# Token-major projections with 512 moving columns, and down weights in 8 KB runs

**Trace summary.** The page is one execution under the profiler, slowest core; times in us unless marked ns, Lnnn a source line. Parts: engine busy times, 40 slices in busy tenths (PEclk is TensorE's granted clock), DMA queues, the critical chain, the costliest instruction groups (busy, mean ns, idle before and its releaser), DMA issues.

```text
span 1358.6 us, 16804 instructions
## 1 busy us (share of the span) xinstructions
PE 1204.8 (89%) x6542; PEld 650.2 (48%) x6542; DVE 396.9 (29%) x728; ACT 243.3 (18%) x371; POOL 236.2 (17%) x126
## 2 busy tenths in 40 slices
PE   5979769998989999999988988898998889898896
PEld 5978768898973343333423233232323233232323
DVE  2838997552341221111211011021111112111102
ACT  4466243345430000000000000000000000000001
POOL 6648655485420000000000000000000000000000
PEclk9989889998989998999999999999999999999999
DMA  7434433344698999999999999999999999999996
GB/s 222 155 94 153 126 123 98 122 158 151 223 361 333 385 413 419 417 416 420 414 423 414 420 416 417 418 415 422 414 422 414 419 418 416 420 415 422 414 420 239
DMA packets 121031, 454.55 MB, mean 335 GB/s; under 512 B 8728, under 2 KB 53984, under 8 KB 88224
## 3 DMA queue, kind: packets, MB, share of 16 engines
q1 hardware_dynamic: 118592, 451.01, 83.6%
q0 software_dynamic: 656, 1.85, 0.6%
q10 hardware_dynamic: 1744, 1.14, 0.3%
HBM read 452.92 MB, written 1.05 MB: 334 GB/s over the span
## 4 chain that ended last, share of the span: by engine, by line
PE 44%; DMA 20%; SPq 18%; DVE 13%; issue 3%; ACT 2%; POOL 1%; DVEq 0%; POOLq 0%; ACTq 0%
SPq L353 17%; PE misc L1107 16%; DMA ring<-in_w_down_dram 14%; PE misc L1160 8%; DMA ring<-in_w_gate_up_dram 6%; PE wide L834 5%; DVE xbc L1326 5%; PE wide L808 4%; PE misc L1079 2%; PE wide L1086 2%; DVE kT L1362 2%; DVE scratch L1414 1%; PE misc L1095 1%; PE wide L820 1%; DVE scratch L1595 1%
## 5 line engine op out<-in xcount | busy, mean ns | idle before, releaser
L1107 PE MATMUL misc<-ring,scratch 128*64 128x512 f32 x1984 | 452.5, 600 | 30.7 <-DMA ring<-in_w_gate_up_dram 29.9
L1107 PEld LDWEIGHTS misc<-ring,scratch 128*64 128x64 f32 x1984 | 131.6, 137 | 333.6 <-issue 229.3
L1160 PE MATMUL misc<-ring,scratch 128*64 128x512 f32 x1024 | 228.3, 595 | 28.0 <-DMA ring<-in_w_down_dram 17.0
L467 POOL TENSOR_TENSOR w_lo<-ring,w_hi 128x1024 fp32r<-128x1024 f32 x88 | 223.1, 2555 | 139.5 <-ACT w_hi L557 139.2
L1578 DVE TENSOR_SCALAR scratch<-misc 128x512 f32<-128x512 f32 x32 | 22.1, 692 | 519.1 <-PE misc L1107 519.1
L1160 PEld LDWEIGHTS misc<-ring,scratch 128*64 128x64 f32 x1024 | 74.8, 137 | 171.2 <-issue 156.4
L557 ACT ACTIVATE w_hi<-ring 128x1024 fp32r<-128x1024 f32 x88 | 92.2, 1054 | 110.3 <-PE wide L808 55.5
L808 PE MATMUL wide<-aT_hi,w_hi 128*128 128x256 f32 x384 | 82.9, 299 | 18.3 <-ACT w_hi L557 17.5
L808 PE MATMUL wide<-aT_lo,w_hi 128*128 128x256 f32 x384 | 81.4, 295 | 0.0
L1079 PE MATMUL misc<-scratch,xn 128*128 128x128 f32 x544 | 67.1, 283 | 12.7 <-DVE scratch L1579 10.4
L1595 DVE COPY scratch<-misc 128x512 f32<-128x512 f32 x16 | 11.1, 692 | 223.4 <-PE misc L1160 223.4
(11 more groups left out here) (285 smaller groups left out, 1027.8 us busy)
## 6 DMA issues: line engine op xcount, KB each, us to landing
ring<-in_w_gate_up_dram SPq DMA_DIRECT2D x248, 1024.0 KB, 20.8
ring<-in_w_down_dram SPq DMA_DIRECT2D x128, 1024.0 KB, 18.8
ring<-in_w_in_dram SPq DMA_DIRECT2D x20, 1024.0 KB, 5.3
ring<-in_w_kv_dram SPq DMA_DIRECT2D x8, 1024.0 KB, 5.3
ring<-in_w_out_dram SPq DMA_DIRECT2D x8, 1024.0 KB, 5.0
ring<-in_w_q_dram SPq DMA_DIRECT2D x4, 1024.0 KB, 5.0
ring<-in_w_o_dram SPq DMA_DIRECT2D x4, 1024.0 KB, 5.0
xbc<-in_w_gate_up_dram SPq DMA_DIRECT2D x4, 1024.0 KB, 13.0
```

The source lines that it names most:

```text
L467: pool.tensor_tensor(w_lo[:, n % UNITS, :, :], slot_view(slot)[:, KH * half:KH * (half + 1), :], w_hi[:, n % UNITS, :, :], ALU.subtract).t ...
L1107: last = pe.matmul(ps[SLOTS * half:SLOTS * (half + 1), n * BANK:(n + 1) * BANK], xsel[:, k, SLOTS * b:SLOTS * (b + 1)], weights(p, chunk)[ ...
L1160: last = pe.matmul(pair_ps[0][SLOTS * b:SLOTS * (b + 1), n * BANK:(n + 1) * BANK], actT[:, b, f % 4, SLOTS * (f // 4):SLOTS * (f // 4 + 1) ...
```

**Starting point.**

| | us |
|---|---|
| time, median of 3 runs | 1359.59 (1359.41 to 1360.41) |
| profiled execution, its own time | 1360.36 |
| span of its profile | 1358.6 |
| PE busy | 1204.8 (89%) |
| DVE busy | 396.9 (29%) |
| ACT busy | 243.3 (18%) |
| POOL busy | 236.2 (17%) |

**Task.**

```python
y = concatenate([y_ssd, y_lru], -1) @ w_out          # (256, 2048) @ (2048, 1024)
kv = mn @ w_kv                                       # v = kv[..., 1024:]
h = h + o @ w_o                                      # (256, 1024) @ (1024, 1024)
# top-4-of-32 experts, for each block of tokens of one expert e:
gu = xb @ w_gate_up[e] + b_gate_up[e]                # w_gate_up[e]: 1024 x 2048
g_ = jnp.minimum(gu[..., ::2], 7.0); u_ = jnp.clip(gu[..., 1::2], -7.0, 7.0)
act = (u_ + 1.0) * (g_ * jax.nn.sigmoid(1.702 * g_))
out = act @ w_down[e] + b_down[e]                    # w_down[e]: 1024 x 1024
```

**Modification.** The chunks of v, `w_out` and `w_o` hold 512 rows and 512 columns in place of 1024 rows and 256 columns. A unit is then two rows of k with 512 columns, and a matmul of these products moves 512 columns; one call, `project_rows`, serves all three. v leaves PSUM after every second chunk, in two copies of 512 columns. For the down weights, partition p holds rows 2p and 2p + 1 of a chunk, which lie side by side in HBM; the transposes of the activation take every second column to match. The bytes and the products stay as they are.

```diff
+        HALF_COLS = D // 2
+        def rows_chunk(w, n):
+            return w[:, KH * (n % 2):KH * (n % 2 + 1), n // 2 * HALF_COLS:(n // 2 + 1) * HALF_COLS]
-        down_v = w_down[0].rearrange("e (c k p) n -> e c p k n", k=2, p=P)
+        down_v = w_down[0].rearrange("e (c p k) n -> e c p (k n)", k=2, p=P)
...
-                sp_.dma_start(slot_view(slot), src).then_inc(ring_landed[slot], 16)
+                dst = ring[:, slot, :].rearrange("p (k s) -> p k s", k=src.shape[1])
+                sp_.dma_start(dst, src).then_inc(ring_landed[slot], 16)
...
-            rest_of_dense = ([w_kv_v[:, :, n * CHUNK_COLS:(n + 1) * CHUNK_COLS] for n in range(KV_CHUNKS)]
-                             + [w_out_v[half, :, :, n * CHUNK_COLS:(n + 1) * CHUNK_COLS]
-                                for half in (1, 0) for n in range(4)]
+            rest_of_dense = ([w_kv_v[:, :, n * CHUNK_COLS:(n + 1) * CHUNK_COLS] for n in range(4)]
+                             + [rows_chunk(w_kv_v[:, :, D:2 * D], n) for n in range(4)]
+                             + [rows_chunk(w_out_v[half], n) for half in (1, 0) for n in range(4)]
                              + [w_q_v[:, :, n * CHUNK_COLS:(n + 1) * CHUNK_COLS] for n in range(Q_CHUNKS)]
-                             + [w_o_v[:, :, n * CHUNK_COLS:(n + 1) * CHUNK_COLS] for n in range(O_CHUNKS)])
+                             + [rows_chunk(w_o_v, n) for n in range(O_CHUNKS)])
...
-                    dst = dst.rearrange("p (k n) -> p k n", k=2)
-                    src = down_v[bass.ds(e, 1), c].rearrange("e p k n -> p (e k) n")
+                    src = down_v[bass.ds(e, 1), c].rearrange("e p n -> p (e n)")
...
-                leave(KV0 + q, dst, ACT.Copy, wide_freed)
+                if q < 4:
+                    leave(KV0 + q, kT[:, 2 * q:2 * q + 2, :], ACT.Copy, wide_freed)
+                elif q % 2 == 0:
+                    make_hi(2 * (KV0 + q) + 6)
+                else:
+                    n = (q - 4) // 2
+                    make_hi(2 * (KV0 + q) + 5)
+                    act.wait_ge(chunk_used, KV0 + q + 1)
+                    for t in range(T):
+                        act.activation(v[:, t, n * BANK:(n + 1) * BANK], wide[:, 2 * n + t, :], ACT.Copy)\
+                            .then_inc(wide_freed, 1)
+                    make_hi(2 * (KV0 + q) + 6)
...
-            def project_rows(c, src, n, first_half, last_half, needs=None):
-                def product(k, w, acts, first, last_pass):
-                    at = n % 2 * CHUNK_COLS
-                    for t in range(T):
-                        last = pe.matmul(wide[:, 2 * t + n // 2, at:at + CHUNK_COLS], acts[:, k, t * P:(t + 1) * P], w,
...
+            def project_rows(c, src, n, banks, first_half, last_half, needs=None):
                 for half in range(2):
-                    split_product(c, half, src, product, needs)
+                    u = 2 * c + half
+                    if needs:
+                        pe.wait_ge(misc_freed["dve"], frees("dve", needs[n % 2]))
+                    hi, lo = (w[:, u % UNITS, :, :].rearrange("p k s -> p (k s)").rearrange("p (k s) -> p k s", k=2)
+                              for w in (w_hi, w_lo))
+                    pe.wait_ge(hi_made, u + 1)
+                    for kk in range(2):
+                        k = KH * (n % 2) + 2 * half + kk
+                        for acts in src:
+                            for t in range(T):
+                                pe.matmul(wide[:, banks[t], :], acts[:, k, t * P:(t + 1) * P], hi[:, kk, :],
+                                          start=(first_half and k == 0 and acts is src[0]), stop=False,
+                                          skip_group_check=True)
+                    pe.wait_ge(lo_made, u + 1)
+                    for kk in range(2):
+                        k = KH * (n % 2) + 2 * half + kk
+                        for t in range(T):
+                            last = pe.matmul(wide[:, banks[t], :], src[0][:, k, t * P:(t + 1) * P], lo[:, kk, :],
+                                             start=False, stop=(last_half and k == KT - 1), skip_group_check=True)
+                    last.then_inc(half_used if half == 0 else chunk_used, 1)
...
                 elif q >= 4:
-                    pe.wait_ge(wide_freed, 8 + q - 3)
-                    project_v(c, mem_T)
+                    n = q - 4
+                    pe.wait_ge(wide_freed, 8 + 2 * (n // 2) + 2)
+                    project_rows(c, mem_T, n, (n // 2 * 2, n // 2 * 2 + 1), True, True)
...
-                project_rows(O0 + n, o_T, n, True, True, ("o1", "o3") if n == 0 else None)
+                project_rows(O0 + n, o_T, n, (n // 2, 2 + n // 2), True, True, ("o1", "o3") if n < 2 else None)
...
+                turns = act_sb[:, b, :].rearrange("s (c p k) -> s c k p", k=2, p=P)
                 for j in range(4):
-                    last = pe.transpose(pair_ps[0][:, j * P:(j + 1) * P], act_sb[:, b, j * P:(j + 1) * P], ident[:, :])
+                    last = pe.transpose(pair_ps[0][:, j * P:(j + 1) * P], turns[:, j // 2, j % 2, :], ident[:, :])
```

More of the change, by code:

```diff
@@ L650, in _ @@
                     act.activation(aT_hi[:, :, :], gg, ACT.Copy).then_inc(lru_hi, 1)
-                dst = kT[:, 2 * q:2 * q + 2, :] if q < 4 else v[:, :, (q - 4) * CHUNK_COLS:(q - 3) * CHUNK_COLS]
-                leave(KV0 + q, dst, ACT.Copy, wide_freed)
+                if q < 4:
[10 more added lines that the diff above has]
+                    make_hi(2 * (KV0 + q) + 6)
                 if q + 1 < 8:
@@ L814, in project_T @@
                     split_product(c, half, src, product, needs)
-            def project_v(c, src):
-                def product(k, w, acts, first, last_pass):
-                    for t in range(T):
[L820 to L823, removed]
-                for half in range(2):
-                    split_product(c, half, src, product, None)
@@ L828, in project_rows @@
-            def project_rows(c, src, n, first_half, last_half, needs=None):
-                def product(k, w, acts, first, last_pass):
-                    at = n % 2 * CHUNK_COLS
-                    for t in range(T):
-                        last = pe.matmul(wide[:, 2 * t + n // 2, at:at + CHUNK_COLS], acts[:, k, t * P:(t + 1) * P], w,
[L835 to L839, removed]
-                    split_product(c, half, src, product, needs)
+            def project_rows(c, src, n, banks, first_half, last_half, needs=None):
+                for half in range(2):
+                    u = 2 * c + half
[18 more added lines that the diff above has]
+                    last.then_inc(half_used if half == 0 else chunk_used, 1)
@@ L979, in _ @@
             for n in range(4):
-                project_rows(OUT0 + n, lru_T, n, True, False)
+                project_rows(OUT0 + n, lru_T, n, (n // 2, 2 + n // 2), True, False)
             pe.wait_ge(ssd_split, 2)
             for n in range(4):
-                project_rows(OUT0 + 4 + n, ssd_T, n, False, True)
+                project_rows(OUT0 + 4 + n, ssd_T, n, (n // 2, 2 + n // 2), False, True)
             norm_turn(2)
```

**Predicted.** The prediction took DMA engines to bound the expert stage and PE the dense stage's token-major chunks. From 1359.6 us it took 9 (stream), 4 (token-major chunks) and 1 (v chunks), giving 1346 us, range 1338 to 1354.

**Outcome.** Run time went down by 0.89%.

| | before | after |
|---|---|---|
| time, median, us | 1359.6 (1359.41 to 1360.41) | 1347.62 (1346.27 to 1348.89) |
| span of the profile, us | 1358.6 | 1345.8 |
| start of the first expert matmul, us | 410.60 | 407.06 |
| DMA packets | 121031 | 96452 |

The ratio is 0.9911, with a 95% interval of 0.9898 to 0.9924. On the spans 12.8 us went: 3.54 us before the first expert matmul, the other 9.3 us in the expert stream behind it.

A forecast was written before the change was run, and what follows sets the result against it.

The forecast's parts named there:

- the twelve token-major chunks: Dense stage, `w_out` and `w_o`: 512-column matmuls save 0.3 us per chunk, 4 us over twelve.
- the v rounds: Dense stage, four v chunks where PE is not fully busy and ScalarE waits for PE: 1 us saved.
- The stream: Expert stage: down chunks in 8 KB runs reach 422 GB/s, saving 0.63 us per pair, 9 us in all.
- The sync queue: Expert stage: issuing takes 29.02 us for eight down chunks, 30.28 us for sixteen up chunks, so run length seems to cost 3%.
- The dense stage: Before the experts, on the path: 4 us saved in twelve token-major chunks and 1 us in the v chunks.
- The feared price of 0.30 us per 512-column matmul: Rival in twelve dense-stage chunks: 17 us lost, 1367 us in total; chance of slower by over 0.2% is 0.05.
- The transposes: Expert stage: the strided operand of the activation's transposes is hidden under the transfers; no time was charged.

**Why the prediction was right, and which term was mis-sized.**

The prediction gave 1346 us, from 9 us in the expert stream, 4 us in the twelve token-major chunks of `w_out` and `w_o`, and 1 us in the v rounds; 1347.62 us was measured. The main cause of the 12 us is the run length of the down weights, that is, how many bytes lie side by side both in HBM and on their partition, 8 KB in place of 4 KB: with them alone changed the kernel took 1350.63 us against 1359.92, 9.3 us less, and with the 512-column projections alone 1356.70 us, 3.2 us less.

*The stream.* The prediction held that the DMA engines set the pace of a pair of experts and that 4 KB runs cost the down chunks 3% of the rate, 0.63 us per pair over 15 pairs. After the change the windows of a pair move 421 to 422 GB/s, where those of down chunks had moved 409; the pair fell from 60.26 to 59.66 us, and the stream behind the first expert matmul became 9.3 us shorter. That the run length does it, and not the content or the place in HBM, took three further kernels, all with ring slots 8320 bytes apart: with down chunks cut into 4 KB runs the dip came back whether the two rows were adjacent (1344.97 us) or 512 KB apart (1344.83 us); with up chunks cut instead, up windows fell to 415 and down windows stayed at 427 GB/s. With nothing cut in such slots the pair took 58.95 us. Per engine, 4 KB runs bring 8 x 128 / 16 = 64 runs more per pair in the down chunks and 128 in the up chunks. In the wider slots they cost 0.52 and 1.13 us per pair, and the change itself saved 0.60 us: 8 to 9 ns per run in all three cases (estimates that spread the runs evenly over 16 engines).

The Trainium skill, in DMA: Bandwidth & Descriptors, "Why small descriptors are slow (HBM only)", names a fixed overhead of about 3 cycles per packet and 32 bytes of metadata per DMA operation. A cost that goes with the number of runs agrees with that in kind; how much of the 8 to 9 ns is due to either, no run here shows. The section calls packing several descriptors into one packet worth it only at 256 B or less. Here the runs themselves became longer, and from 4 KB to 8 KB that was worth 3% of the rate.

*The sync queue.* The prediction took the 29.02 us for issuing eight down chunks, beside 30.28 us for sixteen up chunks, as a sign that runs and not bytes cost time. The conclusion held, but the issue time is no cost itself: after the change the sixteen up chunks took 38.30 us to issue and the stream was faster. In the changed kernel a down chunk of 8 KB runs took 2.46 us to issue, and only 1.44 us (11.53 us for eight) in the kernel whose up chunks were cut into 4 KB runs, so issuing can go faster than it does here. The queue is full, issues wait for room in it, and their time follows the number of runs in each chunk. For the same reason the queue's share of the chain of waits, 18% before and 1% after, was no measure of the gain of 0.9%.

*The dense stage.* This was the mis-sized term: 4 + 1 us forecast, 3.5 us measured at the first expert matmul. The prediction held that every chunk would save 0.3 us, since a 512-column matmul pays what it costs beyond its columns once in place of twice. The matmuls did so: two of 256 columns took 2 x 0.120 us, and one of 512 takes 0.226 us (eight in 1.81 us), as here in `w_o`, whose four chunks saved 5.11 - 3.85 = 1.26 us:

```profile
378.70 1.81 PE wide L845 x8
```

The feared price of 0.30 us per 512-column matmul didn't show. In `w_out` the saving was 1.8 us where eight chunks should have given 2.5: PE now runs close enough to GpSimd to wait for it, and the prediction had no such wait. The chain of waits has GpSimd's pass before PE's at one such place:

```profile
287.63 3.37 POOL w_lo L472
291.04 0.96 PE wide L852 x3
```

Two such waits delay the matmuls of `w_out` by about 0.3 us each, which is most of what is missing; before, its weight loads had one of 0.2 us. The v rounds gave 0.5 us in place of 1: from the SSD head ahead of the first to the one behind the last, four rounds took 33.86 us before and 33.36 us after. A round's projection became 0.3 us shorter, but the SSD heads still wait for VectorE, and half of it came back as idle time there. PE's timeline before and after, with the idle time in brackets:

```profile
245.46 0.87 PE L941 MATMUL misc<-scratch,ring 128*64 128x256 f32 x8 [0.76 <-DVE scratch L1414]
```

```profile
245.15 0.87 PE L955 MATMUL misc<-scratch,ring 128*64 128x256 f32 x8 [0.91 <-DVE scratch L1430]
```

The sum of these three is 3.5 us. That the first expert matmul came 3.54 us earlier in the profile is luck in part: on the way, work that the change doesn't touch gained 1.5 us and lost 1.55 us by TensorE's granted clock, and the two cancelled. These shifts aren't the work of the change, since with the down weights alone changed, and the projections as before, the router's matmuls took 5.60 us too, beside 3.74 us before and 5.29 us after.

*The transposes.* The prediction held the strided operand of the activation's transposes to be hidden under the transfers. It costs something and is hidden: the weight load of one went from 141 to 206 ns, and the pair still follows the DMA rate. With the down chunks in 4 KB runs in the wider slots, the kernel took 1344.97 us with adjacent rows and strided transposes, and 1344.83 us with rows 512 KB apart and plain ones.

**What to carry to other kernels.**

Where the DMA engines are busy all the time, look at the rate in windows that are sorted by what is being transferred: a level 3% lower in one kind of chunk made three quarters of the gain here, and a mean over three pairs (418 GB/s) hid it. A lead read from two profiles carries the scatter of both: the dense stage of one and the same code reached the experts at 410.60 us in one kernel and at 411.58 us in another. An issuing queue that is full shows long issue times without costing any, so read the landing rate and not the issue. When an experiment changes two things at once, as a gap that cuts runs and also widens slots, the windows can part the effects, but a control with the second change alone settles the price.

**What had not been expected of the hardware.**

Ring slots 8320 bytes apart in place of 8192, with nothing else changed, raised the stream from 422 to 427 GB/s and took the kernel from 1347.62 to 1338.08 us, about as much as the run length gave. The Trainium skill, in DMA: Bandwidth & Descriptors, "Where 436 GB/s comes from", puts the ceiling of the ports at 435 GB/s; both rates stay below it, as it says. The same section has the HBM side, about 358 GB/s per core, bind transfers between HBM and SBUF; these loads from HBM ran at 422 and 427 GB/s, and here the measurement decides. Why the padding helps stays open. It moves the slots against each other and every tensor allocated behind them, and no run parted the two.

A transpose whose still operand takes every second float32 loads it in 206 ns in place of 141, and with the plain transposes put back it was 141 ns again. The groups of PE's weight loads for the activation's transposes, before and after (busy us, mean ns, idle before):

```profile
L1123 PEld LDWEIGHTS misc<-ident,scratch 128*128 128x128 f32 x128 | 14.2, 141 | 13.0 <-issue 13.0
```

```profile
L1139 PEld LDWEIGHTS misc<-ident,scratch 128*128 128x128 f32 x128 | 17.7, 206 | 13.0 <-issue 13.0
```
